# Conv LayerNorm and pointwise projection moved into the attention loop of a decoder layer, with P transposes one step later

### Which function is being tuned?

```python
def conformer_conv(a, gate, w_dw, b_dw, ln_g, ln_b, w_pw2, b_pw2):
    u = a * jax.nn.sigmoid(gate)
    u = lax.conv_general_dilated(u, w_dw.astype(u.dtype), window_strides=(1,),
                                 padding=[(CONV_KERNEL - 1, 0)],
                                 dimension_numbers=('NWC', 'WIO', 'NWC'),
                                 feature_group_count=CONV_WIDTH) + b_dw
    u = jax.nn.silu(layer_norm(u, ln_g, ln_b))
    return u @ w_pw2 + b_pw2

def reference(...):
    for l in range(DEPTH):
        h = x @ w_in[l] + b_in[l]
        q = rope(h[..., :o_k].reshape(b, s, N_Q_HEADS, HEAD_DIM), positions)
        k = rope(h[..., o_k:o_v].reshape(b, s, N_KV_HEADS, HEAD_DIM), positions)
        v = h[..., o_v:o_a].reshape(b, s, N_KV_HEADS, HEAD_DIM)
        attn = sliding_window_sink_attention(q, k, v, sinks[l])
        conv = conformer_conv(h[..., o_a:o_g], h[..., o_g:], w_dw[l], b_dw[l],
                              conv_ln_g[l], conv_ln_b[l], w_pw2[l], b_pw2[l])
        mix = jnp.concatenate([attn, conv], axis=-1) @ w_out[l] + b_out[l]
        x = layer_norm(DEEPNORM_ALPHA * x + mix, ln1_g[l], ln1_b[l])
        ffn = (jax.nn.silu(x @ w_gate[l]) * (x @ w_up[l])) @ w_down[l]
        x = layer_norm(DEEPNORM_ALPHA * x + ffn, ln2_g[l], ln2_b[l])
    return x
```

### What was edited?

Three things change in the order of issue; what is computed stays the same. The conv LayerNorm (`cln`) and the eight output chunks of the pointwise projection (`pw`) become items 17 to 25 of the list. Each attention step takes two items instead of one. The transposes of P, their copy and the product with V are put off to the next step, after its scores and softmax have been issued. The pointwise projection also loses the order "all four outputs for each input chunk" (`kouter_group`) that its first half had: an item now needs all eight chunks.

```diff
@@ -577,6 +577,38 @@
                 if c >= 1:
                     items.append(("conv", c - 1))
             items.append(("conv", 7))
+            items.append(("cln", 0))
+            for oc in range(8):
+                items.append(("pw", oc))
+
+            def cln_item():
+                flush_stats()
+                ln_finish(1.0 / 1024, 6, 7)
+                for c in range(8):
+                    S.op("dve", lambda e, c=c: e.tensor_tensor(out=YY[:, c, :], in0=YY[:, c, :], in1=stv[:], op=ALU.mult),
+                         reads=[s_stv], writes=[s_Y[c]])
+                    S.op("pool", lambda e, c=c: e.tensor_tensor(out=YY[:, c, :], in0=YY[:, c, :], in1=stm[:], op=ALU.add),
+                         reads=[s_stm], writes=[s_Y[c]])
+                    S.op("act", lambda e, c=c: e.activation(out=un[:, c, :], in_=YY[:, c, :], func=AF.Silu, bias=pcs(PC_CLB + c),
+                                                            scale=pcs(PC_CLG + c)),
+                         reads=[s_Y[c], s_c], writes=[s_un[c]])
+
+            def pw_item(oc):
+                if oc % 4 == 0:
+                    wstate2["pw"] = w_acquire()
+                wb, wslot = wstate2["pw"]
+                cc = oc % 4
+                bank = 4 + oc % 2
+
+                def mm(e):
+                    r = None
+                    for kc in range(8):
+                        r = e.matmul(PS[:, bank, :], lhsT=wb[:, kc, cc * 128:(cc + 1) * 128], rhs=un[:, kc, :], start=(kc == 0), stop=(kc == 7))
+                    return r
+                S.op("pe", mm, reads=[wslot] + s_un, writes=[s_B[bank]])
+                S.op("act", lambda e: e.activation(out=mixT[:, 8 + oc, :], in_=PS[:, bank, :], func=AF.Identity,
+                                                   bias=pcs(PC_BPW + oc), scale=1.0),
+                     reads=[s_B[bank], s_c], writes=[s_mix[8 + oc]])
 
             def run_item():
                 if not items:
@@ -585,6 +617,10 @@
                 if kind == "pair":
                     pair_item(c)
                     flush_stats()
+                elif kind == "cln":
+                    cln_item()
+                elif kind == "pw":
+                    pw_item(c)
                 else:
                     todo = list(pend_stats)
                     del pend_stats[:]
@@ -600,6 +636,7 @@
             conv_prep(0)
             prepped.add(0)
 
+            pend_T = []
             rmax, mmx, negm, Ex, sums, rden = [sm[:, i, :] for i in range(6)]
             sinkrow = prow[:, 128:144]
             for j in range(4):
@@ -651,41 +688,48 @@
                         out=P[:, sl, k0:256], in0=P[:, sl, k0:256],
                         in1=rden[:, sl].unsqueeze(2).broadcast_to([128, 4, L]), op=ALU.mult), reads=[s_sm[sg]], writes=[s_P[sg]])
 
+                    while pend_T:
+                        pend_T.pop(0)()
                     run_item()
+                    run_item()
 
                     ptps = PS[:, ptb, :].bitcast(BF16)
 
-                    def trp(e, sg=sg, kb0=kb0, ptps=ptps):
-                        r = None
-                        for kb in range(kb0, 2):
-                            for n in range(4):
-                                idx = kb * 4 + n
-                                r = e.transpose(out=ptps[:, idx * 128:(idx + 1) * 128], in_=P[:, 4 * sg + n, kb * 128:(kb + 1) * 128],
-                                                identity=identb[:])
-                        return r
-                    S.op("pe", trp, reads=[s_P[sg], s_c], writes=[s_B[ptb]])
-                    S.op("act", lambda e, sg=sg, kb0=kb0, ptps=ptps: e.activation(
-                        out=PTv[:, 2 * kb0:4, 2 * sg:2 * sg + 2, :],
-                        in_=ptps[:, kb0 * 512:1024].rearrange("p (a c q) -> p a c q", c=2, q=128), func=AF.Identity),
-                        reads=[s_B[ptb]], writes=[s_PT[sg]])
-                    if sg % 2 == 1:
-                        cg = sg // 2
-                        ob = 3
-
-                        def pv(e, cg=cg, ob=ob, j=j, kb0=kb0):
+                    def tpart(sg=sg, kb0=kb0, ptps=ptps, j=j):
+                        def trp(e, sg=sg, kb0=kb0, ptps=ptps):
                             r = None
-                            n = 0
-                            tot = (2 - kb0) * 2
                             for kb in range(kb0, 2):
-                                for rr in range(2):
-                                    r = e.matmul(PS[:, ob, :], lhsT=Vp[:, j + kb, rr, :], rhs=PTv[:, kb * 2 + rr, 4 * cg:4 * cg + 4, :],
-                                                 start=(n == 0), stop=(n == tot - 1))
-                                    n += 1
+                                for n in range(4):
+                                    idx = kb * 4 + n
+                                    r = e.transpose(out=ptps[:, idx * 128:(idx + 1) * 128], in_=P[:, 4 * sg + n, kb * 128:(kb + 1) * 128],
+                                                    identity=identb[:])
                             return r
-                        S.op("pe", pv, reads=[s_V, s_PT[sg - 1], s_PT[sg]], writes=[s_B[ob]])
-                        S.op("dve", lambda e, cg=cg, ob=ob, j=j: e.tensor_copy(
-                            out=mixT[:, 4 * cg:4 * cg + 4, j * 128:(j + 1) * 128], in_=PS[:, ob, :].rearrange("p (c q) -> p c q", q=128)),
-                            reads=[s_B[ob]], writes=s_mix[4 * cg:4 * cg + 4])
+                        S.op("pe", trp, reads=[s_P[sg], s_c], writes=[s_B[ptb]])
+                        S.op("act", lambda e, sg=sg, kb0=kb0, ptps=ptps: e.activation(
+                            out=PTv[:, 2 * kb0:4, 2 * sg:2 * sg + 2, :],
+                            in_=ptps[:, kb0 * 512:1024].rearrange("p (a c q) -> p a c q", c=2, q=128), func=AF.Identity),
+                            reads=[s_B[ptb]], writes=[s_PT[sg]])
+                        if sg % 2 == 1:
+                            cg = sg // 2
+                            ob = 3
+
+                            def pv(e, cg=cg, ob=ob, j=j, kb0=kb0):
+                                r = None
+                                n = 0
+                                tot = (2 - kb0) * 2
+                                for kb in range(kb0, 2):
+                                    for rr in range(2):
+                                        r = e.matmul(PS[:, ob, :], lhsT=Vp[:, j + kb, rr, :], rhs=PTv[:, kb * 2 + rr, 4 * cg:4 * cg + 4, :],
+                                                     start=(n == 0), stop=(n == tot - 1))
+                                        n += 1
+                                return r
+                            S.op("pe", pv, reads=[s_V, s_PT[sg - 1], s_PT[sg]], writes=[s_B[ob]])
+                            S.op("dve", lambda e, cg=cg, ob=ob, j=j: e.tensor_copy(
+                                out=mixT[:, 4 * cg:4 * cg + 4, j * 128:(j + 1) * 128], in_=PS[:, ob, :].rearrange("p (c q) -> p c q", q=128)),
+                                reads=[s_B[ob]], writes=s_mix[4 * cg:4 * cg + 4])
+                    pend_T.append(tpart)
+            while pend_T:
+                pend_T.pop(0)()
             while items:
                 run_item()
             flush_stats()
@@ -698,35 +742,6 @@
                     e.tensor_copy(out=kT[:, 0:128], in_=kT[:, T:T + 128])
                     return e.tensor_copy(out=Vp[:, 0, :, :], in_=Vp[:, 4, :, :])
                 S.op("dve", carry, reads=s_u, writes=[s_uh, s_kT, s_V])
-            ln_finish(1.0 / 1024, 6, 7)
-            for c in range(8):
-                S.op("dve", lambda e, c=c: e.tensor_tensor(out=YY[:, c, :], in0=YY[:, c, :], in1=stv[:], op=ALU.mult),
-                     reads=[s_stv], writes=[s_Y[c]])
-                S.op("pool", lambda e, c=c: e.tensor_tensor(out=YY[:, c, :], in0=YY[:, c, :], in1=stm[:], op=ALU.add),
-                     reads=[s_stm], writes=[s_Y[c]])
-                S.op("act", lambda e, c=c: e.activation(out=un[:, c, :], in_=YY[:, c, :], func=AF.Silu, bias=pcs(PC_CLB + c),
-                                                        scale=pcs(PC_CLG + c)),
-                     reads=[s_Y[c], s_c], writes=[s_un[c]])
-            if dbg_here:
-                dbg_dump("d_un", un.rearrange("p c t -> p (c t)"), s_un)
-            for g in range(2):
-                wb, wslot = w_acquire()
-                banks = [0, 1, 4, 5]
-                if g == 0:
-                    kouter_group(wb, wslot, un, s_un, 8, banks)
-                for cc in range(4):
-                    oc = 4 * g + cc
-                    bank = banks[cc]
-                    if g > 0:
-                        def mm(e, wb=wb, cc=cc, bank=bank):
-                            r = None
-                            for kc in range(8):
-                                r = e.matmul(PS[:, bank, :], lhsT=wb[:, kc, cc * 128:(cc + 1) * 128], rhs=un[:, kc, :], start=(kc == 0), stop=(kc == 7))
-                            return r
```

(4 more changed lines are left out.)

### What does the profiler show before the change?

How to read it: one execution, slowest core, us unless ns; L and a number is a source line. 1 busy time by engine, 2 the same in 40 slices (tenths; PEclk the granted TensorE clock), 3 DMA queues, 4 the chain that set the end, 5 groups by cost and what they waited for, 6 DMA issues and landing times.

```text
span 8111.0 us, 75968 instructions; the slowest of 8 cores (8037.6 to 8111.0 us)
## 1 busy us (share of the span) xinstructions
PE 6175.7 (76%) x28088; PEld 2800.7 (35%) x28640; DVE 2455.6 (30%) x4845; ACT 1827.1 (23%) x2889; POOL 633.6 (8%) x437
## 2 busy tenths in 40 slices
PE   0004789777996789777996689877997779967897
PEld 0001334333443334332443234333443334433343
DVE  0003420364105520254104620254103630164202
ACT  0002320233003320234002420133102430133201
POOL 0000010101001010101001010101001010010101
PEclk9957999889998899888997899988998899988987
DMA  9999734312442134412443034422343134421342
GB/s 120 118 121 132 125 126 154 122 52 92 148 151 93 50 118 160 136 58 73 148 155 114 31 116 163 133 73 73 130 161 121 32 116 144 162 74 62 125 134 95
DMA packets 775307, 914.57 MB, mean 113 GB/s; under 512 B 7872, under 2 KB 745408, under 8 KB 766016
## 3 DMA queue, kind: packets, MB, share of 16 engines
q1 hardware_dynamic: 750000, 782.80, 30.1%
q0 software_dynamic: 24944, 126.88, 11.1%
HBM read 969.42 MB, written 126.88 MB: 135 GB/s over the span
## 4 chain that ended last, share of the span: by engine, by line
PE 58%; DVE 15%; issue 12%; ACT 8%; another core or an unknown queue 2%; POOL 2%; DMA 2%; DVEq 0%; ACTq 0%; SPq 0%; POOLq 0%
PE PS L785 28%; PE PS L814 15%; PE PS L747 5%; DVE sb_U L547 4%; PE PS L458 4%; ACT sb_U L639 2%; DVE sb_sm L646 2%; DVE sb_sm L627 2%; DVE sb_U L650 2%; ACT sb_xT L760 1%; PE PS L332 1%; ACT L639 1%; PE PS L681 1%; POOL sb_R L830 1%
## 5 line engine op out<-in xcount | busy, mean ns | idle before, releaser
L785 PE MATMUL PS<-sb_xT,sb_wbuf 128*128 128x512 bf16 x10536 | 2343.3, 383 | 71.8 <-ACT sb_tmp L791 59.7
L785 PEld LDWEIGHTS PS<-sb_xT,sb_wbuf 128*128 128x128 bf16 x10752 | 1058.7, 99 | 1356.3 <-issue 136.3
L814 PE MATMUL PS<-sb_U,sb_wbuf 128*128 128x512 bf16 x5520 | 1247.3, 386 | 6.4
L458 PE MATMUL PS<-sb_xT,sb_wbuf 128*128 128x512 bf16 x3120 | 739.1, 393 | 337.0 <-DMA sb_wbuf<-w_in_b 314.6
L794 DVE TENSOR_TENSOR sb_U<-PS,sb_tmp 128x512 bf16<-128x512 f32 x352 | 242.0, 691 | 2099.0 <-PE PS L785 1951.9
L814 PEld LDWEIGHTS PS<-sb_U,sb_wbuf 128*128 128x128 bf16 x5632 | 558.8, 99 | 689.7 <-issue 108.3
L791 ACT ACTIVATE sb_tmp<-PS 128x512 f32<-128x512 f32 x352 | 208.4, 596 | 2019.3 <-PE PS L785 1959.7
L458 PEld LDWEIGHTS PS<-sb_xT,sb_wbuf 128*128 128x128 bf16 x3200 | 316.4, 101 | 733.8 <-issue 397.0
L389 ACT ACTIVATE sb_tmp<-sb_R 128x512 bf16<-128x512 f32 x256 | 161.1, 629 | 1552.3 <-DVE sb_R L379 1174.3
L830 POOL TENSOR_TENSOR sb_R<-sb_R,sb_stm 128x512 f32<-128x512 f32 x128 | 209.5, 1672 | 3823.9 <-DVE sb_R L828 3823.9
L559 PE MATMUL PS<-sb_uT,sb_U 128*128 128x512 bf16 x1930 | 490.5, 413 | 5.0 <-issue 2.7
(11 more groups left out here) (111 smaller groups left out, 4369.2 us busy)
## 6 DMA issues: line engine op xcount, KB each, us to landing
sb_wbuf<-w_gu_b SPq DMA_DIRECT2D x176, 2048.0 KB, 9.1
sb_wbuf<-w_down_b SPq DMA_DIRECT2D x128, 1408.0 KB, 6.1
sb_wbuf<-w_in_b SPq DMA_DIRECT2D x48, 2048.0 KB, 8.7
sb_wbuf<-w_out_b SPq DMA_DIRECT2D x32, 2048.0 KB, 9.0
out<-sb_YY POOLq DMA_DIRECT2D x32, 1024.0 KB, 4.2
w_gu_b<-w_gu POOLq DMA_DIRECT2D x2, 12288.0 KB, 422.5
w_down_b<-w_down POOLq DMA_DIRECT2D x2, 11264.0 KB, 628.8
w_gu_b<-w_gu POOLq DMA_DIRECT2D x2, 10240.0 KB, 636.3
```

The lines of the kernel that those rows point to most:

```text
L458: r = e.matmul(PS[:, bank, :], lhsT=wb[:, kc, cc * 128:(cc + 1) * 128], rhs=xT[:, kc, :], start=(kc == 0), stop=(kc == 15))
L785: r = e.matmul(PS[:, bank, :], lhsT=wb[:, kc, cc * 128:(cc + 1) * 128], rhs=xT[:, kc, :], start=(kc == 0), stop=(kc == 15))
L814: r = e.matmul(PS[:, bank, :], lhsT=wb[:, k, cc * 128:(cc + 1) * 128], rhs=hT[:, kg * 11 + k, :], start=(kg == 0 and k == 0), stop=(kg == ...
```

### How fast was the old version?

| | before |
|---|---|
| time, median of 3 runs | 8112.67 us (8069.14 to 8730.05) |
| profiled execution | 8112.67 us, span 8111.0 us |
| PE busy | 6175.7 us (76%) |
| DVE busy | 2455.6 us (30%) |
| ACT busy | 1827.1 us (23%) |
| POOL busy | 633.6 us (8%) |
| chain that ended last | PE 58%, DVE 15%, issue 12%, ACT 8% |
| PE waits at L681 (product with V) for the copy L667 | 84.2 us in 64 waits |
| PE waits at L403 (pointwise projection) for the Silu L707 | 125.1 us in 36 waits |
| granted PE clock from 2650 to 2735 us (attention loop of the third tile) | 0.82 |
| granted PE clock from 2820 to 2880 us (output projection) | 1.00 |

### Did it help?

Run time went up by 2.3%.

Slower by 2.3%: ratio to the kernel before 1.0233, 95% interval 1.0203 to 1.0264. The changed kernel then takes 8261 to 8270 us in five runs, and the kernel before 8064 to 8078 us in five runs besides its profiled one.

A forecast was written before the change was run, and what follows sets the result against it. PE, running its queue in order and waiting for DVE's softmax chain, was taken as the bound. 152 + 33 + 73 = 258 us a tile against 253, 40 us lost over eight tiles: 8140 us, range 8010 to 8260.

The forecast's parts named there:

- the wait of the product with V: In the eight dense steps of a tile, PE waiting for V's product: 2.5 us mean in each step.
- 47 us a tile removed: In the attention steps, PE's transposes would no longer wait for the normalised P: 377.6 us in all.
- about 5 us given back in every second step: Dense attention steps: P's copy queues behind ACT's exponentials, so the product with V and later PE items wait about 5 us.
- the term for the eight dense steps: Eight attention steps carry all pairs and convolutions at 19 us a step, 152 us a tile.
- balance in a tile: From a tile's first scores to its output projection: 258 us after against 253 before, 5 us a tile lost.
- PE's own work: In the eight dense steps, 63 matmuls of about 14.4 us plus 2 us of small work a step.
- LayerNorm with the first projection item: Step 9 runs softmax and LayerNorm in series on DVE before the first projection: some 33 us of idle PE.
- The sparse steps: Seven softmax steps with little or no PE work, about 9.8 us each, plus 4.5 for last transposes: 73 us.
- The 253 us of before: One tile before the change, first scores to output projection: about 218 us attention steps, 35 LayerNorm and pointwise projection.
- The sum's own 40 us: Whole kernel: 5 us lost in each tile makes 40 us over eight tiles.
- The prediction's way to a slower end: Sparse half keeps PE's clock low into output projection, ACT's order stalls V longer: 25 us a tile, 8310 us, chance 0.15.

### Why was the prediction wrong?

The prediction was 8140 us, 28 above the median of before, with 8010 to 8260 as the range and "within 2%" as the likeliest outcome. The kernel came out 2.3% slower, at 8261 to 8270 us.

**The main cause is the second list item in each attention step.** Put alone onto the kernel with the deferral, with LayerNorm and projection left behind the loop, it took the time from 8078 to 8262 us (one run each), +184 us, where the whole change made +197 between the fastest runs. Taken out of the changed kernel alone, it gave back less, 126 us (8261 to 8134), because there the new form of the projection costs time of its own. The second item packs the convolutions and input projections, PE's only filler, into the first eight of sixteen steps ("dense" below). Those get shorter by 46 us a tile (211.1 to 164.7 in the third), but the steps without filler still take about 8.4 us each, because that is the softmax chain on DVE and ACT: eight of them took 67.3 us with PE busy for 19.7. The prediction had this mechanism and forecast that it would nearly balance.

**The deferral brought nothing.** Alone it took 8078 us against 8064 to 8078 before. The transposes' wait fell from 377.6 to 25.9 us and the wait of the product with V rose from 84.2 to 376.9, because the copy between them stands in ACT's queue behind the next step's exponentials. The prediction had this too: 47 us a tile removed, and about 5 us given back in every second step. With the copy issued ahead of the exponentials the same kernel took 7902 us, 2% less than before; in the changed kernel the same edit gave 8087 us instead of 8261. So the two parts add up nearly independently: +184 to +197 for the items, nothing for the deferral, -173 to -175 for an order that the change does not have.

**Moving LayerNorm and projection into the list neither cost nor helped with two items a step**: 8261 us with it, 8262 without. It puts 64 matmuls under the sparse steps (the last eight, without convolutions), and pays for that with a projection that waits for all eight scaled chunks, 24 us of standing PE in each tile where it was 16. With one item a step only the price is left, 56 us (8134 against 8078).

**The step that failed is the term for the eight dense steps**: forecast 152 us, measured 164.7. The prediction put the waits for PSUM banks at nothing, and they took 14.6 us a tile. With it the balance in a tile, forecast as 258 us against 253, came out as 270 against 250. The terms, in the third tile:

- Eight dense steps. PE's own work was sized exactly (131 us forecast, 131.6 measured), and the wait of the product with V well (20 us forecast, three waits of 5.7 to 6.1 us measured, 18 in all). Left out were the banks: two items in a row share bank 4, so a pair item stood 7.7 us in the first step behind the exponentials and a sigmoid, and 2.3 us in every second step behind the three ACT passes of a convolution, 14.6 us a tile. All four kernels with two items a step have these waits at 101 us in all, the three with the deferral and one item at 31 to 33, and the kernel before at 3. So they come with the second item, deferral or not: 98 us more than before, half the size of the loss. No run gave the items other banks; what that would win is open.
- LayerNorm with the first projection item, forecast 33 us of idle PE, took 35.6 with the item in it. The sparse steps, forecast 73 us, took 69.8. Both were good.
- The 253 us of before were read from the slowest core, whose span was 8111 us; core 0, at 8050.6 us, has 250.2 for the same tile. The forecast time was then set upon the median of 8112.67 us, which is that same run; the other undisturbed ones lie at 8064 to 8078. The sum's own 40 us would give 8153 upon it; 8140 was written.
- The first tile was taken to be like the others. It grew by 42 us, not by 20: in its dense steps PE waits for w_in's weights for 114 us (72.1, 25.0, 10.0 and 6.7) where the sixteen steps before waited 94, so that the last convolution ended only 23 us sooner while the sparse half cost as much as elsewhere. This is read from the traces and was not tried by itself.
- The clock behind the sparse steps was not in the sum. The output projection's 32 first matmuls took 9.00 us in the changed kernel's third tile, at a granted clock of 0.79, where 31 took 7.07 before at 1.00; over the kernel its matmuls took 475.7 us instead of 458.5, 2 us a tile.

The prediction's way to a slower end, 8310 us, was a low clock into the output projection together with a longer stall of V, 25 us a tile. The measured 20 us a tile are near that number by luck, for they came another way: the stall was no longer than in the sum, the clock cost 2 us a tile there, and the largest part was the banks, which no rival named.

The sum by the traces of core 0: 184 us in the attention and conv stretches and 31 us outside them, of which 17 are the output projection's matmuls; together 215 of the 217 us between its two spans.

### What carries over to other kernels?

Filler work for an engine has to last as long as the chain that it fills: 16 steps with one item each beat 8 steps with two and 8 with none by 184 us here, though all the work and every dependency were the same. Put two such items back to back only when you have checked which PSUM bank each of them writes and what must read it out first: here that was 101 us of waits. When work is put off by a step to hide a wait, follow the whole chain behind it through every queue: its next link must be issued ahead of whatever in that queue waits for newer data, which here decided between no gain and 175 us. And price the baseline on the core and in the run whose rows carry the sum.

### What did the runs show of the hardware?

In this kernel waits cost PE more than their length. With the copy ahead of the exponentials, the dense half of the third tile lost 14 us of waits and also 6.6 us of PE busy time for the same matmuls (131.6 to 125.0 us), at a granted clock of 0.96 instead of 0.91. In the LayerNorm stall the granted clock was 0.55 in the mean, near the lower of its two levels (0.5 is 1.2 GHz, 1.0 is 2.4 GHz), and in the eight steps without items 0.52. The Trainium skill's page "TensorE: Matmul & The Clock Gate" (section "What's actually happening") says that the throttled state is the default and that activity releases it; the granted clock in these stretches agrees.
